# Modulation vectors in a two-block transformer kernel: contraction tiles on four strips of the array's columns

**Profile.** How to read it: one execution, slowest core, us unless ns; L and a number is a source line. 1 busy time by engine, 2 the same in 40 slices (tenths; PEclk the granted TensorE clock), 3 DMA queues, 4 the chain that set the end, 5 groups by cost and what they waited for, 6 DMA issues and landing times. The chain is left out here.

```text
span 7383.8 us, 58134 instructions
## 1 busy us (share of the span) xinstructions
PE 5836.7 (79%) x21450; PEld 3543.8 (48%) x21450; DVE 1993.4 (27%) x3692; ACT 1159.2 (16%) x1864; POOL 153.5 (2%) x292
## 2 busy tenths in 40 slices
PE   8877677777777776687676667689866999999998
PEld 2356556565656556453334443333323444444443
DVE  0034443444443443201221342200182101101101
ACT  0111221212121221111311101210102100101001
POOL 0000000000000000000000000000000000000000
PEclk9888788787888788898687767799987999999999
DMA  7400000000000000111001000022100666666664
GB/s 283 154 26 12 6 12 9 9 12 9 12 9 12 6 9 1 40 34 49 0 23 35 17 23 15 23 74 82 43 34 23 269 271 261 249 259 245 269 257 182
DMA packets 74088, 620.03 MB, mean 84 GB/s; under 512 B 8144, under 2 KB 9296, under 8 KB 29264
## 3 DMA queue, kind: packets, MB, share of 16 engines
q1 hardware_dynamic: 73936, 617.79, 22.1%
HBM read 615.66 MB, written 2.10 MB: 84 GB/s over the span
## 5 line engine op out<-in xcount | busy, mean ns | idle before, releaser
L2261 PE MATMUL ps<-moe_up_ring,moe_xg 128*128 128x512 f32 (+1 forms) x2304 | 929.3, 557 | 10.4 <-ACT moe_xg L2305 10.4
L642 PE MATMUL ps<-dn_xx,dn_mt 128*128 128x128 f32 x2304 | 490.5, 400 | 331.4 <-DVE dn_mt L894 303.1
L2261 PEld LDWEIGHTS ps<-moe_up_ring,moe_xg 128*128 128x128 f32 x2304 | 435.8, 190 | 480.7 <-issue 472.1
L642 PEld LDWEIGHTS ps<-dn_xx,dn_mt 128*128 128x128 f32 x2304 | 452.7, 301 | 363.4 <-DVE dn_mt L894 285.0
L571 PE MATMUL ps<-u,dn_ring 128*128 128x256 f32 (+1 forms) x1536 | 571.2, 511 | 7.3 <-DMA dn_ring<-dn_w 7.3
L916 DVE TENSOR_TENSOR dn_xx<-dn_xx,ps 128x1024 f32<-128x1024 f32 (+1 forms) x288 | 325.9, 1131 | 896.9 <-PE ps L656 896.7
L2280 PE MATMUL ps<-moe_down_ring,moe_ht 128*128 128x512 f32 x1056 | 474.4, 592 | 0.0
L656 PE MATMUL ps<-dn_xx,dn_y 128*128 128x128 f32 x2304 | 432.5, 283 | 0.0
L2364 DVE TENSOR_TENSOR moe_hidden<-moe_act,ps 128x256 f32<-128x256 f32 x144 | 57.4, 399 | 1307.7 <-ACT moe_act L2322 1307.7
L655 PE MATMUL ps<-dn_y,dn_xx 128*128 128x128 f32 x1920 | 379.4, 280 | 0.0
L571 PEld LDWEIGHTS ps<-u,dn_ring 128*128 128x128 f32 x1536 | 297.9, 206 | 145.6 <-issue 120.6
(11 more groups left out here) (469 smaller groups left out, 6384.9 us busy)
## 6 DMA issues: line engine op xcount, KB each, us to landing
moe_up_ring<-moe_up SPq DMA_DIRECT2D x120, 2048.0 KB, 9.2
moe_down_ring<-moe_down SPq DMA_DIRECT2D x120, 1024.0 KB, 4.9
mod_ring<-mod_w SPq DMA_DIRECT2D x36, 2048.0 KB, 7.8
dn_ring<-dn_w SPq DMA_DIRECT2D x48, 512.0 KB, 3.5
moe_up_ring<-moe_up_narrow SPq DMA_DIRECT2D x24, 1024.0 KB, 6.6
ffn_ring<-ffn_up SPq DMA_DIRECT2D x22, 1024.0 KB, 4.8
moe_down_ring<-moe_down_narrow SPq DMA_DIRECT2D x24, 512.0 KB, 3.5
ffn_d_ring<-ffn_down SPq DMA_DIRECT2D x8, 1408.0 KB, 6.1
```

The lines of the kernel that those rows point to most:

```text
L642: last = nc.tensor.matmul(k.ps[:, a, (n % 4) * P:(n % 4 + 1) * P], mt[:, n, :], xx[:, n, 0, :], start=True, stop=True)
L2261: last = nc.tensor.matmul(k.ps[:, ch % 2, 0:w], xg[:, kt, :], up_ring[:, ch % UR, kt * w:(kt + 1) * w], start=(kt == 0), stop=(kt == KT - 1))
```

**Old kernel.**

| what | us |
|---|---|
| median of 3 runs | 7391.37 |
| lowest and highest run | 7382.28, 7394.74 |
| span of the profiled execution | 7383.8 |
| TensorE matmul busy | 5836.7 (79%) |
| VectorE busy | 1993.4 (27%) |
| ScalarE busy | 1159.2 (16%) |
| modulation stage, first load issued to last addition's start | 14.95 to 308.15 |

**Computes.**

```python
def adaln(cond, w, b):
    return jax.nn.silu(cond) @ w + b                      # cond: 1024, w: 1024 x n

# first block, for each of its two layers i (w is 1024 x 3072)
sc_lat, sc_ctx = jax.nn.silu(c), jax.nn.silu(c_ctx)
shift, scale, gate = jnp.split(sc_lat @ ada_w[i] + ada_b[i], 3, axis=-1)
shift_c, scale_c, gate_c = jnp.split(sc_ctx @ ada_w[i] + ada_b[i], 3, axis=-1)
u_lat = rms_norm(h_lat, norm_g[i]) * (1.0 + scale[:, None]) + shift[:, None]
...
# second block: adaln(c, mod_w, mod_b) and adaln(c_ctx, mod_w, mod_b), w 1024 x 6144, for two layers
```

**Change tried.**

`mod_cond` grows from 4 to 32 columns for each contraction tile. VectorE clears it, and ScalarE's silu, which now waits for that, writes the first 4 columns of each. Contraction tile kt goes to strip kt mod 4: its output is partitions 32 j to 32 j + 31 of the bank, so each strip of 32 array columns accumulates two tiles, with a start flag of its own. The four partial sums then stand in rows 0 to 3 of each strip, among zeros. ScalarE copies all 128 rows. The turn multiplies each 128 x 128 piece with a constant 128 x 4 matrix (`strips`), which is one where the row within its strip equals the column: it turns and sums at once.

```diff
+COND_COLS = 32
+STRIPS = P // COND_COLS
...
-        cond = c.enter_context(nc.sbuf_tensor("mod_cond", [P, KT, CONDS], FP32))
+        cond = c.enter_context(nc.sbuf_tensor("mod_cond", [P, KT, COND_COLS], FP32))
...
+        padded = sem("mod_padded")
...
-            nc.scalar.activation(cond[:, :, :].rearrange("p a b -> p (a b)"), k.vec("conds"),
+            act.wait_ge(padded, 1)
+            nc.scalar.activation(cond[:, :, 0:CONDS], k.vec("conds").rearrange("p (a b) -> p a b", b=CONDS),
                                  ACT.Silu).then_inc(cond_ready, 1)
...
-                    nc.scalar.activation(row[0:CONDS, s, :], k.ps[0:CONDS, s, :], ACT.Copy).then_inc(row_ready, 1)
+                    nc.scalar.activation(row[:, s, :], k.ps[:, s, :], ACT.Copy).then_inc(row_ready, 1)
...
-                        last = nc.tensor.matmul(k.ps[:, MOD_SLOTS + s, t * CONDS:(t + 1) * CONDS], row[0:CONDS, s, t * P:(t + 1) * P],
-                                                k.ident[0:CONDS, 0:CONDS], start=True, stop=True)
+                        last = nc.tensor.matmul(k.ps[:, MOD_SLOTS + s, t * CONDS:(t + 1) * CONDS], row[:, s, t * P:(t + 1) * P],
+                                                k.con("strips"), start=True, stop=True)
...
-                        last = nc.tensor.matmul(k.ps[0:CONDS, s, :], cond[:, kt, :], ring[:, s, kt, :],
-                                                start=(kt == 0), stop=(kt == KT - 1))
+                        j = kt % STRIPS
+                        last = nc.tensor.matmul(k.ps[j * COND_COLS:(j + 1) * COND_COLS, s, :], cond[:, kt, :], ring[:, s, kt, :],
+                                                start=(kt < STRIPS), stop=(kt >= KT - STRIPS))
...
+            nc.vector.memset(cond[:, :, :], 0.0).then_inc(padded, 1)
...
+    s.put("strips", i % COND_COLS == np.arange(CONDS)[None, :])
```

**Outcome.** Change in run time: -1.5%.

The changed kernel takes 7277.9 us (median of 4 runs, 7274.6 to 7279.9) against 7390.2 us (4 runs, 7382.3 to 7394.7): a ratio of 0.985, 95% interval 0.9836 to 0.9864. The forecast was 7289 us, range 7271 to 7335. The profiled execution spans 7278.1 us, 105.7 us less than the one of before.

A forecast was written before the change was run, and what follows sets the result against it. PE was taken to bound the modulation stage at 7.89 us a group, DMA next at 4.89. 35 x (7.89 - 5.05) = 99.4 us plus 3.0 for the last group gave 102.4 us off, so 7289 us, range 7271 to 7335.

The forecast's parts named there:

- What bounds the kernel, and what is next: Modulation stage: PE sets the pace at 7.89 us a group; the next bound is DMA at 4.89 us.
- Nine slots: Matmul group: eight f32 matmuls need 9 record slots instead of 16, PE gaining 3.00 us a group; chance 0.56.
- the rival: Modulation matmuls: all four strips run at once in 4 slots, only DMA counts, 110 us gained, 7281 us; chance 0.14.
- 0.16 us for imperfect meshing: Modulation groups: PE and DMA at the same 4.89 us pace miss each other sometimes, adding 0.16 us, so 5.05 us.
- The sum of 102.4 us: Whole gain in the modulation stage: 99.4 us from 35 group pitches, plus 3.0 us from the last group's matmuls.
- 7.6 us between the span and the median: Whole kernel: the runs' median of 7391.4 us lies 7.6 us over the profiled span, so 7281.4 becomes 7289 us.
- A slot's 12 us: Weight ring: a slot is held 7.8 us for start-up and transfer and about 4 us of matmul, 12 of 14.7.
- The padding, the turn, the copy, the clearing: Modulation stage: wider weight loads, 128-row turn, 128-row copy and the operand's memset are hidden or cost nothing.
- the 0.9 us bound from L2057: Turn over 128 rows: upper end of its cost, 8 x 0.112 us a group; nothing was taken.
- Slower, by the clock: Rival in the modulation stage: granted clock drops to the 1.2 GHz level, 9.4 us a group, 7445 us; chance 0.05.
- The condition for a loss: Modulation stage: mean clock under about 0.56, where 3.86 / clock + 1.0 passes 7.89 us a group.
- After the stage: Norm's matmuls behind the stage: a clock dip may shift either way, bounded by 3 us, taken as 0.

The follow-up runs named there:

- the pair order: Changed kernel with neighbouring contraction tiles on the same strip instead of strips in turn: 7273.2 us; 7215.1 us with weight loads cut to an eighth.

**Why the prediction was right, and which step was wrong.**

*What bounds the kernel, and what is next.* Right. PE set 7.89 us and DMA was next at 4.89; measured are 4.90 with the queue full for 171 us at 425 GB/s (429 read from 6 us), a group as short with two strips as with four, and 2.93 as soon as the loads are cut. The share of 1.00 at a full queue was the reading that paid. The Trainium skill's limit of about 358 GB/s from HBM for a core ("DMA: Bandwidth & Descriptors", Specifications) was passed for the whole stage in this one-core program: the measurement decides.

*Nine slots.* Wrong. The forecast let only neighbours overlap, the second record of one matmul with the first of the next, because it held starts to the program's order. The records start four at a time, 4 pitches instead of 9; the pair order shows that a free strip is not held up by what stands ahead. The rule behind this step, matmuls starting in program order ("TensorE: Matmul & The Clock Gate" of the Trainium skill, Part 3), does not hold here for starts on different strips. The rule of the rival, up to four times for 32 columns ("TensorEngine Tiling (Array Packing)" of the Trainium skill, Theoretical Speedup), is met: 16 pitches against 4. The rival with its own sum (35 x 3.00 + 5.1 = 110 us, 7281 us), at a chance of 0.14, is what happened: 109.85 us at the end of the stage. So the time came out within 11 us though PE's pace was wrong by 2 us a group, 4.89 against 2.93. That is no merit of the nine slots: any pace of PE under 4.89 us disappears behind the loads, as the prediction said itself.

*0.16 us for imperfect meshing.* Wrong size: 4.90 less 4.89 leaves 0.01. The term rested on PE being a second server of the same pace, and PE's own pace is 2.93. The sum of 102.4 us is 7.4 short of the 109.85: 35 x 0.15 = 5.3 us here, and 2.1 for the last group, 5.1 us shorter and not 3.0. The forecast of 7289 us is 11 too high; the other 4 are 1.3 in the norm and the spread of the runs.

*7.6 us between the span and the median.* Little of it is time around the execution. In every run whose span is on record, of both kernels, the time is 1.8 us above the span, so most of the 7.6 is that the profiled execution of before was faster than the median. It did no harm: since the gain is taken off the median, it drops out of the forecast.

*A slot's 12 us.* Right in the number, for other reasons: with two slots one comes round in 12.0 us, but as 8.4 of load and 3.6 of four pitches at the lower clock, not as 7.8 and nine pitches at the full one. That the two sum to 12 again is chance.

*The padding, the turn, the copy, the clearing.* Right. The turn's pair is 1.95 us against 1.94, within the 0 that was taken and far from the 0.9 us bound from L2057. The copy is 597 ns against 593 expected. The clearing takes 0.27 us, weight loads of 32 columns 110 ns at the median against 87, hidden. That a load hides under a matmul of the same rows also disagrees with the Trainium skill's rule for row groups ("TensorE: Matmul & The Clock Gate", Part 3), now on four strips.

*Slower, by the clock.* The mechanism was half there: the granted clock in the stage fell to 0.77 from 1.00, in pieces at the 1.2 GHz level, with PE waiting for weights in between. The condition for a loss, a mean of 0.56 at nine slots, was not reached. But in such a piece PE is slower than the loads even with four slots:

```profile
47.16 3.64 PE L224 MATMUL ps<-mod_ring,mod_cond 128*32 128x512 f32 x16
50.73 3.58 PE L215 MATMUL ps<-const,mod_row 128*128 128x4 f32 x16
...
54.23 6.48 PE L224 MATMUL ps<-mod_ring,mod_cond 128*32 128x512 f32 x32
```

From start to start the 16 records take 3.57 us and two turns 3.50, so a group takes 3.57 + 1.75 = 5.3 us, over the DMA's 4.89. The loads ahead in the ring cover that: from 56 to 61 us the clock was 0.60 and PE busy throughout, and the DMA still moved 429 GB/s. By an estimate from these rows, a stage at the lower level throughout would be 35 x 0.4 = 14 us longer. With two strips, PE denser, the clock stayed at 1.00 and the stretch was the same, 171.30 us against 171.24.

*After the stage.* Taken as 0 within 3 us: the norm came out 1.3 us shorter.

**What to carry to other kernels.**

When an engine at 100% is to be relieved, read the pace of the next resource where it is full for a moment, here DMA with three loads queued. The gain is the difference, as long as the relieved engine gets below that pace. Matmuls with few output rows can be dealt to strips of the array's columns with plain f32 operands, here in either of two orders of the tiles at the same time; the sum over strips was free since a turn follows anyway. Once the queue is full, the next gain is to move other stages' work under it, 11 to 14 us here.

**What the runs showed of the hardware.**

- f32 matmuls on four strips of 32 columns start together: 16 records of 512 columns in 1.93 us, 7.03 on one strip; two strips of 64 take 8 pitches (4.51 us a group with its turn, against 2.93 and 7.80).
- A record on a free strip passes nine that stand ahead of it and wait for busy strips: four start within 0.04 us in the pair order, and a group takes 2.94 us.
- A turn (eight records) takes 0.98 us between matmuls of 4, 32 or 64 columns and 0.81 between matmuls of 128.
- The core took 425 GB/s from HBM for 171 us on end; before, with a load at a time (7.8 us each, one a group of 7.89), it was 264.
- The granted clock had a mean of 0.77 in the stage with four strips, where PE was busy for 80% of it, and 1.00 with two strips, where it was busy for 94%; the stage took 171 us in both.
